# Weighting expert rows in place and summing them by fp32 transposes onto a feature-major residual

## The chip, the core and the metric

The kernel runs on one core of a Trainium2 chip (trn2). The metric is the device time of one execution in microseconds (us); the times below are medians of several executions. TensorE is called PE here, VectorE DVE, ScalarE ACT, GpSimd POOL and SyncE SP, as in the profile.

## What is computed

The reference is two transformer blocks over 512 tokens of 1024 features, batch 1. The change touches only the last layer, the mixture of single-row experts, and the norm behind it:

```python
def peer(hn, w_q, sub_keys, u_emb, v_emb):      # hn: 512 x 1024, normed
    ...                                          # top-k over product keys: 128 experts per token
    u = u_emb[ec]                                # 128 rows of u for each token
    a = jax.nn.gelu(jnp.einsum('nd,nkd->nk', xc, u))
    return jnp.einsum('nk,nkd->nd', gc * a, v_emb[ec])
...
h = h + peer(rmsnorm(h, peer_norm_g), ...)       # h is the residual
return rmsnorm(h, final_norm_g)
```

Each token picks 8 heads x 16 experts. All is fp32.

## The kernel before

Until about 1260 us the kernel runs the two blocks up to the second attention over the memory. Then the expert stage begins and lasts to the end. The 512 tokens are four tiles of 128 tokens, a token on each partition. An "item" is one tile and one head (pair) with its 16 experts; there are 32 items, so 512 "rows" (`N_ROWS`). A row is one gather by POOL (`indirect_dma_start`, L2465): for each of the 128 tokens the 8 KB of one expert, 1024 values of u and 1024 values of v side by side (1 MB in all), into one of the row places of `ROW_KB`. Rows 0 to 69 rotate over 7 places, rows 70 to 204 over 9, the rest over 14. POOL issues a row only when the row that had its place before has been used (`row_used`).

Items alternate between two tiles: 0 and 1 for items 0 to 15, 2 and 3 for items 16 to 31. Rows are worked in batches (`BATCHES`) of two; the last four rows are batches of one. For each batch, in program order on each engine:

- DVE: `dots` (L2305) of each row, 1024 products and their sum against the token's normed features; then a piece of the key selection for the item two ahead (`best_keys`, `best_pairs`, `experts`), then `weigh` (L2314), which multiplies the gelu by the gate.
- ACT: `activate` (L1626), the gelu of the dots; then, after `weigh`, `diagonals` (L1635), which writes one 128x128 diagonal matrix of the weights for each row.
- PE: `weighted_rows` (L1232), two 128x512 fp32 matmuls a row, diagonal times v, summed over a tile's rows in two PSUM banks with tokens on the partitions. Each fp32 matmul stands in the trace as two weight loads and two MATMUL records. Between batches PE has the query and key products for later items (L1201, L1214), and up to batch 80 the second half of the memory attention (`second_half`: L1119, L1129, L1138, L1173).

The residual of a tile is turned to token-major before (`token_major`, L1187, from `X` or `XB`), copied into `HTT` by ACT, and `add_y` adds the two banks at the tile's end. The final norm of tiles 0 and 1 stands in item 20, that of tile 2 in item 31: `square(2)` and its root on ACT behind batch q=2 of the item, `finish` on DVE behind q=4 (q counts the batches of an item; the last item has ten, q=6 to 9 with one row each). Tile 3 is finished behind the last row.

## Time and profile before

| what | value |
|---|---|
| time, median of 3 | 2616.03 us (2614.63 to 2616.11) |
| span of the profiled execution | 2610.4 us |
| time outside that span (median less span) | 5.6 us |
| PE, DVE, ACT busy share of the span | 89%, 55%, 26% |
| mean granted PE clock | 0.966 |
| moved by the gathers | 549.07 MB of 655.09 MB |

The profiled execution's own time is given only by its span, from its first to its last instruction. The median of the runs counts 5.6 us more, which lie before and behind it; a change inside the span moves both alike. Granted clock 1.00 is 2.4 GHz and 0.50 is 1.2 GHz.

### The profile page before, as it was taken

How to read it: one execution, taken by the hardware profiler on the slowest of the kernel's cores; microseconds unless marked ns; L12 is line 12 of the kernel's file. 1: busy time of each engine (PE TensorE's matmuls, PEld its weight loads, DVE VectorE, ACT ScalarE, POOL GpSimd, SP SyncE). 2: the span in 40 equal slices, each digit the busy share in tenths (PEclk: the TensorE clock that was granted, in tenths of full speed). 3: DMA queues.
4: the chain of work that ended last, by engine and by line, in shares of the span. 5: the costliest groups of instructions: out<-in, count | busy, mean ns of one | idle time of the engine just before them, and what ended most of it. 6: DMA issues, size and time to landing. Idle time of an engine off the chain costs nothing.

```text
span 2610.4 us, 23382 instructions
## 1 busy us (share of the span) xinstructions
PE 2315.4 (89%) x7780; PEld 1235.5 (47%) x7780; DVE 1432.9 (55%) x3734; ACT 682.3 (26%) x1633; POOL 606.6 (23%) x566
## 2 busy tenths in 40 slices
PE   7999999999999989899988998898878878788886
PEld 3456554456554465458644444444334333343332
DVE  0010332055540966421776777787777677677775
ACT  2010013126320145412343222233222232222222
POOL 0002000010000000000244434445434444344441
PEclk8999999999999989999999999999999999999989
DMA  8101423100112100140699999999999999999996
GB/s 339 65 33 65 194 101 125 37 28 1 40 65 97 69 33 33 36 175 33 251 406 393 415 421 422 421 411 421 421 421 421 422 421 421 423 421 421 422 421 274
DMA packets 83798, 655.09 MB, mean 251 GB/s; under 512 B 9394, under 2 KB 9682, under 8 KB 11362
## 3 DMA queue, kind: packets, MB, share of 16 engines
q0 software_dynamic: 75760, 549.07, 50.9%
q1 hardware_dynamic: 7922, 104.55, 10.3%
q8 instruction: 64, 1.05, 0.2%
q14 instruction: 52, 0.43, 0.0%
HBM read 651.48 MB, written 2.10 MB: 250 GB/s over the span
## 4 chain that ended last, share of the span: by engine, by line
PE 55%; DMA 32%; DVE 8%; issue 2%; ACT 2%; POOL 0%; SPq 0%; DVEq 0%; POOLq 0%; ACTq 0%; PEldq 0%
DMA arena<-in_peer_uv,newton 30%; PE psum L596 21%; PE psum L1232 10%; PE psum L682 3%; PE psum L1108 2%; DVE arena L2305 2%; DMA arena<-in_weights 2%; PE psum L1173 1%; PE psum L836 1%; PE psum L890 1%; PE psum L1044 1%; DVE arena L2283 1%; PE psum L1201 1%; DVE small L2284 1%; PE psum L844 1%
## 5 line engine op out<-in xcount | busy, mean ns | idle before, releaser
L1232 PE MATMUL psum<-arena 128*128 128x512 f32 x2048 | 966.6, 620 | 212.3 <-ACT arena L1635 209.6
L2305 DVE CUSTOM_DVE_ANT_0 arena<-arena 128x1024 f32<-128x1024 f32 x512 | 620.8, 1224 | 283.6 <-DMA arena<-in_peer_uv,newton 279.9
L2465 POOL DMA_INDIRECT arena<-in_peer_uv,newton x512 | 564.3, 1102 | 834.7 <-PE psum L1232 709.9
L1232 PEld LDWEIGHTS psum<-arena 128*128 128x128 f32 x2048 | 394.0, 198 | 696.4 <-issue 691.8
L596 PE MATMUL psum<-arena 128*128 128x512 f32 (+2 forms) x1440 | 551.2, 544 | 10.6 <-ACT arena L1385 5.2
L596 PEld LDWEIGHTS psum<-arena 128*128 128x128 f32 (+1 forms) x1440 | 271.1, 189 | 287.8 <-issue 276.6
L1317 ACT ACTIVATE arena<-psum 128x512 f32<-128x512 f32 (+10 forms) x316 | 167.3, 546 | 661.4 <-PE psum L596 306.9
L1635 ACT ACTIVATE arena<-ident,newton 128x128 f32<-128x128 f32 x512 | 177.8, 394 | 266.6 <-DVE newton L2314 264.5
L1626 ACT ACTIVATE arena<-arena 128x2 f32<-128x2 f32 (+1 forms) x258 | 52.5, 203 | 659.3 <-DVE arena L2305 659.2
L1201 PE MATMUL psum<-arena 128*128 128x256 f32 x480 | 122.3, 380 | 1.9 <-DMA arena<-in_weights 1.5
L1201 PEld LDWEIGHTS psum<-arena 128*128 128x128 f32 x480 | 91.0, 190 | 63.2 <-issue 54.4
L682 PE MATMUL psum<-arena 128*128 128x512 f32 x192 | 85.2, 606 | 2.6 <-DMA arena<-in_weights 2.3
L2052 DVE SCALAR_TENSOR_TENSOR arena<-arena,vec 128x512 f32<-128x512 f32 x120 | 80.9, 749 | 0.0
L2381 POOL DMA_DIRECT2D arena<-in_sub_keys x1 | 0.5, 534 | 320.7 <-PE psum L1108 320.7
L2314 DVE TENSOR_TENSOR newton<-newton,arena 128x2 f32<-128x2 f32 (+1 forms) x258 | 42.0, 163 | 49.2 <-ACT arena L1626 44.9
L682 PEld LDWEIGHTS psum<-arena 128*128 128x128 f32 x192 | 37.2, 195 | 49.9 <-issue 46.9
L1173 PE MATMUL psum<-arena 128*128 128x256 f32 x256 | 60.4, 379 | 0.3 <-PE psum L1173 0.3
L1883 DVE TENSOR_SCALAR newton<-psum 128x512 f32<-128x512 f32 (+1 forms) x11 | 6.5, 594 | 96.4 <-PE psum L663 88.5
L1108 PE MATMUL psum<-arena 128*128 128x256 f32 x256 | 57.0, 379 | 0.9 <-ACT arena L1317 0.9
L1173 PEld LDWEIGHTS psum<-arena 128*128 128x128 f32 x256 | 48.3, 190 | 18.2 <-issue 13.1
L1108 PEld LDWEIGHTS psum<-arena 128*128 128x128 f32 x256 | 48.4, 190 | 8.2 <-issue 1.7
L2402 POOL TENSOR_TENSOR arena<-arena 128x768 f32<-128x768 f32 x4 | 7.2, 1804 | 193.3 <-ACT arena L1317 193.3
(318 smaller groups left out, 2034.2 us busy)
## 6 DMA issues: line engine op xcount, KB each, us to landing
arena<-in_weights SPq DMA_DIRECT2D x47, 2048.0 KB, 8.6
arena<-in_peer_uv,newton POOLq DMA_INDIRECT x512, 24.9
arena<-in_xin SPq DMA_DIRECT2D x1, 3072.0 KB, 27.8
arena<-in_fnet_w POOLq DMA_DIRECT2D x1, 2048.0 KB, 20.1
arena<-in_cmp_w POOLq DMA_DIRECT2D x1, 2048.0 KB, 7.5
out<-arena SPq DMA_DIRECT2D x4, 512.0 KB, 11.8
arena<-in_pool_band POOLq DMA_DIRECT2D x1, 1280.0 KB, 9.7
arena<-in_dft_l POOLq DMA_DIRECT2D x1, 1028.0 KB, 12.1
```

Of the source, the lines that this page charges most:

```text
L596: ins = mm(bank(j, n, p1=m), w[:, k, 0:m], src[:, k, lo:lo + n], start=(k == 0), stop=(k == kc - 1))
L682: ins = mm(bank(j), H[:, k, t * P:(t + 1) * P], w[:, :, k, :], start=(k == 0), stop=(k == KC - 1))
L1108: ins = mm(bank(j, HL), w[:, c % 4, k, :], HM[:, s, k, :], start=(k == 0), stop=(k == KC - 1))
L1173: ins = mm(bank(j, HL), w[:, c % 4, k, :], MO[:, s, k, :], start=(k == 0), stop=(k == KC - 1))
L1201: ins = mm(bank(j, HL, HL * p), PQW[:, 2 * (hp % 2) + p, k, :], (HA, HB)[s][:, k, :], start=(k == 0), stop=(k == KC - 1))
L1232: ins = mm(bank(j_y[t][q]), DIAG[i % 4], ROW[ROW_PLACE[i]][:, D + 512 * q:D + 512 * q + 512], start=first, stop=last)
L1317: ins = fn(dst, bank(j, n, lo, p0, p1), func)
L1626: fn(x, x, ACT.Gelu_apprx_tanh).then_inc(S["gelu_done"], 1)
L1635: fn(DIAG[i % 4], ident[:, :], ACT.Copy, scale=GATES[:, n, e:e + 1]).then_inc(S["diag_ready"], 1)
L2052: ins = v.scalar_tensor_tensor(out=CACC[:, c, :], in0=src, scalar=w, in1=CACC[:, c, :], op0=ALU.mult, op1=ALU.add)
L2305: v.tensor_tensor_reduce(out=u, in0=u, in1=HNT[ITEM_TILE[i // 16]][:, :], scale=1.0, scalar=0.0, op0=ALU.mult, op1=ALU.add, accum_out=DOTS ...
L2465: g.indirect_dma_start(out=ROW[ROW_PLACE[i]][:, :], out_offset=None, in_=a["peer_uv"], in_offset=bass.IndirectOffsetOnAxis(ap=IDX[:, n, e: ...
```

## The change

ACT no longer makes diagonals. `scale_rows` multiplies the v half of a landed row by its weight in place (128x1024, one instruction a row). PE no longer multiplies by a diagonal: it transposes the weighted row in eight 128x128 pieces, each of which adds onto the same two banks, which are now feature-major. The bank begins with the residual: `seed(t)` writes it by eight 128x128 products with the identity, for tiles 0 and 1 ahead of the first gather, for tiles 2 and 3 at their first row. At a tile's end the two banks are copied out (ACT one, DVE one), transposed back (`turn_sum`) and copied to `HTT`. The residual's own transposes (`j_tx`) and `add_y` are gone. The gather of row 0 waits for the seeds in place of the copied transposes. The work for tile 2's final norm stands later in the last item: `square(2)` behind q=5, `finish` behind q=7. The residual's second half stays in `XB` at 112 KB longer, so the fourteenth row place moves to another slot.

```diff
-ROW_KB = [..., 184, 32, 96, 112]
+ROW_KB = [..., 184, 32, 96, 16 * QUERY_SLOT]
...
+            def seed(t):
+                for m in range(KC):
+                    if m % 4 == 0:
+                        claim(pe, j_y[t][m // 4])
+                    src = X[:, m, t * P:(t + 1) * P] if t < 2 else XB[:, m, (t - 2) * P:(t - 1) * P]
+                    ins = mm(bank(j_y[t][m // 4], P, (m % 4) * P), ident[:, :], src, start=(m % 4 == 0), stop=False)
+                ins.then_inc(S["seeded"], 1)
...
-                    pe.wait_ge(row_full[ROW_PLACE[i]], 16 * ROW_USE[i])
-                    pe.wait_ge(S["diag_ready"], i + 1)
-                    for q in range(2):
-                        ins = mm(bank(j_y[t][q]), DIAG[i % 4], ROW[ROW_PLACE[i]][:, D + 512 * q:D + 512 * q + 512],
-                                 start=first, stop=last)
+                    if t >= 2 and n == TILE_FIRST[t] and e == 0:
+                        seed(t)
+                    pe.wait_ge(S["row_scaled"], i + 1)
+                    for m in range(KC):
+                        ins = mm(bank(j_y[t][m // 4], P, (m % 4) * P), ROW[ROW_PLACE[i]][:, D + m * P:D + (m + 1) * P], ident[:, :],
+                                 start=False, stop=last and m % 4 == 3, is_transpose=True)
...
+            def turn_sum(t, q):
+                read_out(pe, [j_y[t][q]])
+                token_major(j_yt[t][q], HNT[t].rearrange("p (m f) -> p m f", f=P), 4 * q, 0)
...
-            def diagonals(b):
+            def scale_rows(b):
                 act.wait_ge(S["wgt_ready"], b + 1)
                 for i in BATCHES[b]:
-                    if i >= 4:
-                        act.wait_ge(S["row_used"], i - 3)
+                    act.wait_ge(row_full[ROW_PLACE[i]], 16 * ROW_USE[i])
                     n, e = divmod(i, 16)
-                    fn(DIAG[i % 4], ident[:, :], ACT.Copy, scale=GATES[:, n, e:e + 1]).then_inc(S["diag_ready"], 1)
+                    v_row = ROW[ROW_PLACE[i]][:, D:2 * D]
+                    fn(v_row, v_row, ACT.Copy, scale=GATES[:, n, e:e + 1]).then_inc(S["row_scaled"], 1)
...
-                    if (n, q) == (31, 2):
+                    if (n, q) == (31, 5):
                         square(2)
                         roots(2, 3)
...
             fn(spare_col[:, :], eps_col[:, :], ACT.Abs_reciprocal_sqrt)
+            copy_out(j_y[3][0], HNT[3][:, 0:512])
             for q in range(2):
-                act.wait_ge(S["last_sum"], q + 1)
-                fn(JUNK[...], HTT[3][...], ACT.Square, accum_out=last_sq[:, q:q + 1])
+                full(act, j_yt[3][q])
+                if q == 1:
+                    act.wait_ge(S["last_gain"], 1)
+                fn(JUNK[...], bank(j_yt[3][q]), ACT.Square, accum_out=last_sq[:, q:q + 1])
...
-                    if (n, q) == (31, 4):
+                    if (n, q) == (31, 7):
                         finish(1, 2, 3)
...
-            read_out(pool, j_tx[0])
+            pool.wait_ge(S["seeded"], 2)
```

The first place is PE's program from the first scores of the expert stage into its first batches. L1273 and L1282 of before (L1281 and L1290 now) are the first queries and their scores, L1187 transposes, L1225 the seeds, L1108 the memory queries, L1201 and L1214 the query and key products, L1232 (now L1238) the work on the rows.

```order
-L1187 MATMUL psum<-ident,arena 128x128 x28
...
+L1290 MATMUL psum<-arena 128x128 x2
+L1187 MATMUL psum<-ident,arena 128x128 x16
+L1225 MATMUL psum<-arena,ident 128x128 x16
 L1108 MATMUL psum<-arena 128x256 x24
 L1201 MATMUL psum<-arena 128x256 x16
 L1214 MATMUL psum<-arena 128x128 x4
-L1232 MATMUL psum<-arena 128x512 x4
...
+L1238 MATMUL psum<-ident,arena 128x128 x16
```

Sixteen of 32 transposes are gone and 16 seeds stand in their place, ahead of the memory queries; a batch of two rows is 16 small instructions instead of 4 long ones.

The second place is ACT's program from the last batch of two rows (q=5 of item 31) to the end, first before:

```order
L1635 ACTIVATE arena<-ident,newton 128x128 [waits row_used]
L1626 ACTIVATE arena<-arena 128x1 [waits u_dotted]
L1635 ACTIVATE arena<-ident,newton 128x128 [waits row_used,wgt_ready]
L1712 ACT_TABLE_LOAD
L1712 ACTIVATE small<-small 128x1
L1715 ACTIVATE arena,small<-arena 128x512 [waits last_sum]
L1719 ACTIVATE small<-small 128x1 [waits last_sq]
L1715 ACTIVATE arena,small<-arena 128x512 [waits last_sum,last_root]
```

and now (L1652 and L1656 are tile 2's square and root, L1638 the gelu, L1647 the scaled row):

```order
L1647 ACTIVATE arena<-arena,newton 128x1024 [waits row_full1]
L1652 ACTIVATE arena,small<-arena 128x1024 [waits y_free]
L1656 ACT_TABLE_LOAD
L1656 ACTIVATE small<-small 128x1 [waits fin_sq]
L1638 ACT_TABLE_LOAD
L1638 ACTIVATE arena<-arena 128x1 [waits u_dotted]
...
L1727 ACT_TABLE_LOAD
L1727 ACTIVATE small<-small 128x1
L1329 ACTIVATE arena<-psum 128x512 [waits bank_full2]
L1733 ACTIVATE arena,small<-psum 128x512 [waits bank_full2]
L1737 ACTIVATE small<-small 128x1 [waits last_sq]
L1733 ACTIVATE arena,small<-psum 128x512 [waits last_gain,bank_full3,last_root]
```

Tile 2's square, root and the two table loads moved from the stretch of two-row batches to directly ahead of the gelu of the first single row, and a copy of a bank now stands between the last table load and the last squares.

## Rows read from the trace of the kernel before

**Rows 1.** The page: slices of the span, DMA queues, costliest groups.
```profile
DMA  8101423100112100140699999999999999999996
q8 instruction: 64, 1.05, 0.2%
...
L1232 PE MATMUL psum<-arena 128*128 128x512 f32 x2048 | 966.6, 620 | 212.3 <-ACT arena L1635 209.6
L2305 DVE CUSTOM_DVE_ANT_0 arena<-arena 128x1024 f32<-128x1024 f32 x512 | 620.8, 1224 | 283.6 <-DMA arena<-in_peer_uv,newton 279.9
...
L1635 ACT ACTIVATE arena<-ident,newton 128x128 f32<-128x128 f32 x512 | 177.8, 394 | 266.6 <-DVE newton L2314 264.5
```

**Rows 2.** Windows: PE, PEld, DVE, ACT, POOL busy, PE clock, DMA share, GB/s.
```profile
1290.00:1460.00 170.00, 152.35 (x444) 81.89 (x443) 125.32 (x346) 57.58 (x145) 73.24 (x66) 0.97 1.00 402
1460.00:1800.00 340.00, 297.32 (x834) 152.24 (x833) 259.19 (x707) 96.15 (x258) 148.32 (x137) 0.98 1.01 419
1800.00:2580.00 780.00, 633.04 (x1519) 290.79 (x1517) 564.07 (x1504) 205.15 (x552) 333.93 (x302) 0.95 1.01 421
...
2596.00:2600.00 4.00, 2.74 (x7) 1.10 (x7) 1.97 (x5) 1.01 (x4) 0.00 (x0) 1.00 0.05 20
```

**Rows 3.** The gathers, line L2465, of 1290 to 1440 us.
```profile
DMA to landing us min/median/max: 6.9/8.8/14.8
```

**Rows 4.** The same line, 1810 to 2000 us.
```profile
DMA to landing us min/median/max: 22.5/26.4/32.6
```

**Rows 5.** Timeline, start of the stage: start, length, engine, line, count, idle before.
```profile
1244.97 6.49 PE L1273 MATMUL psum<-arena 128*128 128x128 f32 x48
...
1254.71 3.22 PE L1187 MATMUL psum<-ident,arena 128*128 128x128 f32 x28
...
1263.80 1.02 POOL L2465 DMA_INDIRECT arena<-in_peer_uv,newton  x1 [91.94 <-DVE newton L2287]
...
1279.96 0.69 ACT L1635 ACTIVATE arena<-ident,newton 128x128 f32<-128x128 f32 x2 [0.23 <-DVE newton L2314]
```

**Rows 6.** Timeline, one batch of the early stretch.
```profile
1372.19 0.69 ACT L1635 ACTIVATE arena<-ident,newton 128x128 f32<-128x128 f32 x2 [0.23 <-DVE newton L2314]
...
1376.68 3.60 PE L1232 MATMUL psum<-arena 128*128 128x512 f32 x8
...
1378.84 0.94 POOL L2465 DMA_INDIRECT arena<-in_peer_uv,newton  x1 [3.36 <-PE psum L1232]
```

**Rows 7.** Timeline of PE, two transposes in a stretch at clock 0.50.
```profile
936.92 0.70 PE L1016 MATMUL psum<-ident,arena 128*128 128x128 f32 x2 [1.19 <-DVE arena L2126]
```

**Rows 8.** Timeline, the last 35 us.
```profile
2575.95 1.04 ACT L1640 ACTIVATE arena<-arena 128x1024 f32<-128x1024 f32 x1
...
2580.01 0.20 ACT L1626 ACTIVATE arena<-arena 128x2 f32<-128x2 f32 x1
...
2585.10 0.16 DVE L2314 TENSOR_TENSOR newton<-newton,arena 128x2 f32<-128x2 f32 x1 [0.27 <-ACT arena L1626]
...
2587.34 1.22 DVE L2305 CUSTOM_DVE_ANT_0 arena<-arena 128x1024 f32<-128x1024 f32 x1
...
2590.22 0.69 ACT L1635 ACTIVATE arena<-ident,newton 128x128 f32<-128x128 f32 x2 [0.23 <-DVE newton L2314]
...
2594.54 1.23 DVE L2305 CUSTOM_DVE_ANT_0 arena<-arena 128x1024 f32<-128x1024 f32 x1 [1.90 <-DMA arena<-in_peer_uv,newton]
...
2596.04 0.16 DVE L2314 TENSOR_TENSOR newton<-newton,arena 128x1 f32<-128x1 f32 x1 [0.27 <-ACT arena L1626]
...
2601.09 0.16 DVE L2314 TENSOR_TENSOR newton<-newton,arena 128x1 f32<-128x1 f32 x1 [0.27 <-ACT arena L1626]
...
2601.70 1.28 ACT L1712 ACT_TABLE_LOAD   x1
2602.99 0.20 ACT L1712 ACTIVATE small<-small 128x1 f32<-128x1 f32 x1
...
2604.76 0.63 ACT L1715 ACTIVATE arena<-arena 128x512 f32<-128x512 f32 x1
```

More of the change, by code:

```diff
@@ L311, in build @@
         EQ = area(92, 16, 16)
-        DIAG = [area(93 + i / 2, P) for i in range(4)]
         mod_ab = sm(48).rearrange("p (c s) -> p c s", s=2)
@@ L512, in build @@
         j_sc0 = [J.take(1), J.take(2)]
-        j_tx = [[J.take(k) for k in (0, 3, 5, 7)]]
         j_th = [[J.take(k) for k in (4, 6, 0, 3)]]
@@ L516, in build @@
         j_pq = [None, J.take(4)]
-        j_sc = [None, J.take(2)]
-        j_y = [[J.take(2 * (t % 2)), J.take(2 * (t % 2) + 1)] for t in range(4)]
+        j_sc = [None, J.take(6)]
+        j_y, j_yt = [], []
+        for t in range(4):
+            j_y.append([J.take(2 * (t % 2)), J.take(2 * (t % 2) + 1)])
+            j_yt.append([J.take(2 * (t % 2)), J.take(2 * (t % 2) + 1)])
         for hp in range(2, HEADS2):
@@ L526, in build @@
         j_rms_pe.append(J.take(7))
-        j_tx.append([J.take(k) for k in (5, 6, 5, 6)])
         j_th.append([J.take(k) for k in (7, 5, 6, 7)])
@@ L1303, in _ @@
                     weighted_rows(b)
+                    if q == 2 and n - 1 in TILE_LAST:
+                        for half in range(2):
+                            turn_sum(ITEM_TILE[n - 1], half)
                     if n % 2 == 0 and n // 2 + 2 < HEADS2:
@@ L1308, in _ @@
                     second_half(b)
+            for half in range(2):
+                turn_sum(3, half)
         @block.scalar
@@ L1701, in _ @@
                         topk_exp(n + 2)
-                    diagonals(b)
+                    scale_rows(b)
+                    if n - 1 in TILE_LAST and q in (0, 4):
+                        t = ITEM_TILE[n - 1]
+                        if q == 0:
+                            copy_out(j_y[t][0], HNT[t][:, 0:512])
+                        else:
+                            full(act, j_yt[t][0])
+                            freed(fn(HTT[t][:, 0:512], bank(j_yt[t][0]), ACT.Copy), j_yt[t][0])
+                            read_out(act, [j_yt[t][0]])
+                            act.sem_inc(S["y_free"], 1)
                     if n % 2 == 1 and n // 2 + 2 < HEADS2:
@@ L2337, in _ @@
             select(1)
[L2338 removed]
+            read_out(dve, j_th[0])
             for n in range(ITEMS):
@@ L2355, in _ @@
                         finish(0, 0, 2)
-                    if (n, q) == (31, 4):
+                    if (n, q) == (31, 7):
                         finish(1, 2, 3)
                     second_half(b)
-            for q in range(2):
+            sum_out(3)
+            for q in (1, 0):
                 half = slice(512 * q, 512 * q + 512)
-                full(dve, j_y[3][q])
-                v.tensor_tensor(HTT[3][:, half], HTT[3][:, half], bank(j_y[3][q]), ALU.add).then_inc(S["last_sum"], 1)
-            for q in range(2):
-                half = slice(512 * q, 512 * q + 512)
-                dve.wait_ge(S["last_sum"], q + 1)
-                v.tensor_tensor(LAST_G[:, half], HTT[3][:, half], FING[:, half], ALU.mult).then_inc(S["last_gain"], 1)
+                full(dve, j_yt[3][q])
+                if q == 0:
+                    dve.wait_ge(S["last_sq"], 1)
+                v.tensor_tensor(LAST_G[:, half], bank(j_yt[3][q]), FING[:, half], ALU.mult).then_inc(S["last_gain"], 1)
             dve.wait_ge(S["last_root"], 2)
```

62 lines of the change are left out of this document (25 added, 37 removed).

## The prediction, made before the changed kernel ran

> **What bounds the kernel now.** I read the page first. In its second half the DMA engines are 9 tenths busy or more in every full slice [rows 1], and the windows say what that means: from 1800 to 2580 us they move 421 GB/s at a share of 1.01 [rows 2]. That is the expert stage, and it is DMA-bound: a row is 1.05 MB, so 421 GB/s is 2.49 us a row whatever the engines do. PE looks fuller than anything (967 us in L1232 alone), but it sat idle 212 us in front of that line, and DVE idled 280 us waiting for gathers [rows 1].
>
> Then I looked for the places where the stage is not at 421. There are two. From 1290 to 1460 us (7 row places) it moves 402 GB/s [rows 2]. The gathers there land a median 8.8 us after issue [rows 3], against 26.4 us with 14 places [rows 4]: there the queue is short, and POOL issues late because `row_used` comes late. That costs 170 x (421 - 402)/421 = 7.7 us. With 9 places it moves 419: 340 x 2/421 = 1.6 us. The second place is the end: at 2596 to 2600 the DMA share is 0.05 [rows 2], about one engine of 16, which is still bringing the last rows; behind the last landing everything is latency.
>
> So three terms decide: when the gathers start, how much of the 9.3 us of lost transfer comes back, and how long the end takes.
>
> **The change part by part.**
>
> *PE's work on a row.* Now 8 MATMUL records for two rows take 3.60 us, 1.8 a row [rows 6]. The new instruction is the form of L1187: 28 in 3.22 us, 0.115 each [rows 5], so 8 are 0.9 us. PE gets back 0.9 us a row, 460 us of busy time in all. In the steady part this is worth nothing, since the transfer covers both. No row shows a transpose that adds onto a filled bank; between nothing extra and doubled (1.8, as now) I take nothing extra.
>
> *ACT's work on a row.* A diagonal is 0.39 us [rows 1], a pair 0.69 [rows 6]. A 1024-wide pass takes 1.04 and a 512-wide one 0.63 [rows 8], so 512 elements more cost 0.41 and 896 more 0.72. Scaling is 1.11 us a row and 2.13 a pair, 1.44 more in each 5 us. ACT is busy 58 of 170 us in the early stretch [rows 2]; with 34 pairs it is 107 of 170, still no bound, but the next gelu can wait behind it.
>
> *From weigh to a free place, in the early stretch.* With PE free the second row of a pair was ready 0.39 + 3.60, about 4.0 us after weigh; now 2.13 + 0.9, about 3.1. The first row gains nothing (0.4 + 1.8 against 1.1 + 0.9). But PE was not free: in one batch the diagonals are made at 1372.19, PE begins at 1376.68, after scores and queries, and the gather that waits for the first of the rows goes out at 1378.84, with POOL idle 3.36 us before it [rows 6]. PE is busy 152 of 170 us there [rows 2]; 68 rows x 0.9 = 61 us less brings it to 91. That backlog of about 4 us should go, and with it most of the 9.3 us. I take 4 back net: DVE's selection between dots and weigh stays in the loop, ACT's extra passes push some gelus, and the start is later, below. Ends: 9.3 back, or nothing.
>
> *The start.* The first gather goes out at 1263.80, released by DVE's indices [rows 5]. The seeds are 16 products of two records at 6.49/48 = 0.135 us [rows 5]: 4.3 us, in place of 16 transposes (1.8 us), and they wait for ACT to empty banks 0 and 3, some 0.8 us. PE passes them about 3.4 us later than the 1257.9 at which the 28 transposes ended, near 1261.3: before the indices are ready, so the first gather does not move. If the seeds were 3 us longer they would be late, one for one. What does move is the first weighted pair, which stands behind the memory queries and queries on PE and the query and score copies on ACT: from 1279.96 [rows 5] to about 1283.4. The first seven gathers and 2 MB of weights cover that almost; at most 1 us is lost, inside the 4 above.
>
> *The residual.* 32 transposes, 8 copies and 8 adds go; 16 more seeds, 32 back-turns and 16 copies of 0.6 us come, beside the transfer, except for tile 3.
>
> *The end.* Rows land at 2.49 us, and DVE starts the dot of row 509 at 2594.54. Now work it with the new order, from ACT's pair at 2590.22 [rows 8]. Scaling ends at 2592.35. Behind it stand `square(2)`, its root and both table loads, which took 2575.95 to 2580.01, 4.06 us [rows 8]: the gelu of row 508 can begin at 2596.41. DVE waits for it in `weigh` with row 509's dot queued behind; that dot starts at 2596.7 and its weigh comes 1.50 later (2594.54 to 2596.04 [rows 8]), 2598.2. Then `finish` on DVE, 2.24 us (2585.10 to 2587.34 [rows 8]): dot 510 at 2600.45, dot 511 at 2602.05, its weigh at 2603.55 against 2601.09 [rows 8]. That is +2.5 us. Both pieces did lie where two rows a batch gave slack.
>
> Behind that weigh the second 512-wide square began 3.67 us later (2604.76 [rows 8]). Now: scaling 1.30, table load and dummy 1.49, copy of bank 0 0.6, four transposes 0.7, square and its sum 0.85, variance 0.35: 5.3. That is +1.65; from there on the path is the same.
>
> **The clock.** The granted clock is 0.95 in the late window with PE busy 633 of 780 us [rows 2]; the new row work leaves PE idle some 3 us of each 5 in the items without queries. Two transposes at 0.50 took 0.70 us [rows 7], about double. In the steady part 8 of them would be 1.8 us, as now, so it costs only at the end: 0.5 us for the four turns. I take 0.3. The Trainium skill (TensorE: Matmul & The Clock Gate, Part 4) says that transposes do not count as work that raises the clock; by it the end would cost the 0.5 in full.
>
> **Sum.** 2610.4 + 2.5 + 1.65 + 0.3 - 4.0 = 2610.9 in the span; with the 5.6 us outside it 2616.5. Nothing measurable, because gain and loss are of one size.
>
> **Rivals.**
> 1. *The early loss does not come back* (20%). For it: DVE's selection stands in the same loop, and ACT gets 1.44 us a pair. Against it: POOL waited for PE L1232 [rows 6]. Time: 2610.9 + 4.0 + 1.0 for the late start = 2615.9, 2621.5 with what lies outside. Slower; it decides once less than 0.1 us of the late `row_used` is gained.
> 2. *All comes back* (10%): 2610.9 - 5.3 = 2605.6, so 2611.2, faster by 0.2%. Against it: the late start.
> 3. *PE at half clock in the early stretch* (8%). Then a row costs 1.8 us on PE and the second row of a pair is free 2.1 + 1.8 + 0.8 = 4.7 us after weigh, 0.7 later than now. With 7 places that comes back each 7 rows, ten times: 7 us. On top of rival 1 that is 2623 in the span, 2628.5. Against it: the queries and attention products stay there and keep PE at work.
> 4. *More instructions to bring* (6%). PE has 8 more a row, less one wait: 3584 more. The page's instruction queue took 64 packets and 1.05 MB [rows 1], 16 KB each, for 15,560 PE records and its waits: 14 packets more. On one engine at 421/16 = 26.3 GB/s that is 0.62 us each, 9 us if all fall to the engine that lands last: 2625. Against it: 64 packets are 1.05 of 655 MB, and if they spread over the engines the last one sees under 1 us. The Trainium skill (Runtime: NRT & Kernel Launch, Instruction fetch mechanics) gives 256 instructions a block and calls the fetch mostly hidden; by it this is nothing. The trace agrees on the size of a packet.
>
> **How the numbers follow.** The forecast has 56%. It is 2616.5, own range 2612.5 to 2620.5 (1 to 7 us back). For 8 in 10 I reach to rival 1 with a slow clock above, and to rival 2 below: 2611.2 to 2624. 0.2% is 5.2 us, about what a measurement of this kernel can tell: faster (under 2610.8) 8%, slower (over 2621.3) 26%, same 66%.
>
> **What would show it.** Right: POOL's first gather near 1263.8; 1290 to 1460 above 410 GB/s and PE near 90 of 170 us; 421 GB/s from 1800 on; L1238 at about 0.11 us a record; the last dots waiting for ACT, not for DMA, by about 2.5 us; 3.7 growing to 5.3 between the last weigh and the second square. Wrong: a first gather behind the seeds, a GB/s below 421 in the steady part, DVE waiting long for the gelu in every batch, or the last rows landing later than about 2600.

## The result and the profile after

The changed kernel takes 2619.84 us (median of 20, 2616.58 to 2625.23), the kernel before, measured beside it, 2614.59 us (20 runs, 2610.68 to 2618.65). The ratio is 1.0022, 95% interval 1.0016 to 1.0029: slower by 5.7 us, between 4.2 and 7.6 (differences of times are here and below ratio times 2614 us; the medians differ by 5.2). I had predicted 2616.5 us in a range of 2611.2 to 2624.

What lies outside the span is not the 5.6 us that I had taken. Every execution was timed together with its span: the kernel before has 2.2 to 2.5 us outside it, the changed one 1.8. The rest of the 5.6 was the profiled execution itself, which was a short one: its span is 2610.4 us, the others of the same kernel have 2608.3 to 2618.9.

First I cut the stage at instants that both profiles have. Here is the changed kernel's timeline, start and end of the stage:

```profile
1266.28 1.02 POOL L2487 DMA_INDIRECT arena<-in_peer_uv,newton  x1 [91.94 <-DVE newton L2305]
...
1274.01 1.03 POOL L2487 DMA_INDIRECT arena<-in_peer_uv,newton  x1 [2.90 <-PEq L623]
...
1281.22 0.33 SPq L552 DMA_DIRECT2D arena<-in_weights  x1
...
1285.32 2.19 ACT L1647 ACTIVATE arena<-arena,newton 128x1024 f32<-128x1024 f32 x2 [0.23 <-DVE newton L2332]
...
2594.70 2.19 ACT L1647 ACTIVATE arena<-arena,newton 128x1024 f32<-128x1024 f32 x2 [0.23 <-DVE newton L2332]
2595.47 1.22 DVE L2323 CUSTOM_DVE_ANT_0 arena<-arena 128x1024 f32<-128x1024 f32 x1 [0.81 <-DMA arena<-in_peer_uv,newton]
...
2596.79 1.04 ACT L1652 ACTIVATE arena<-arena 128x1024 f32<-128x1024 f32 x1
...
2597.94 1.28 ACT L1656 ACT_TABLE_LOAD   x1
...
2599.55 1.28 ACT L1638 ACT_TABLE_LOAD   x1
2600.84 0.20 ACT L1638 ACTIVATE arena<-arena 128x1 f32<-128x1 f32 x1
2601.08 0.16 DVE L2332 TENSOR_TENSOR newton<-newton,arena 128x1 f32<-128x1 f32 x1 [4.38 <-ACT arena L1638]
...
2607.97 0.16 DVE L2332 TENSOR_TENSOR newton<-newton,arena 128x1 f32<-128x1 f32 x1 [0.27 <-ACT arena L1638]
...
2610.73 0.58 ACT L1329 ACTIVATE arena<-psum 128x512 f32<-128x512 f32 x1
...
2611.74 1.20 PE L1187 MATMUL psum<-ident,arena 128*128 128x128 f32 x8 [0.30 <-PE psum L1238]
...
2613.79 0.60 ACT L1733 ACTIVATE arena<-psum 128x512 f32<-128x512 f32 x1 [0.36 <-DVE arena L2387]
```

The dot that starts at 2595.47 is that of row 508, the last one that waits for its gather. Its counterpart in the timeline of the kernel before:

```profile
2590.98 1.23 DVE L2305 CUSTOM_DVE_ANT_0 arena<-arena 128x1024 f32<-128x1024 f32 x1 [0.80 <-DMA arena<-in_peer_uv,newton]
```

With the first gather, the last weigh and the end of the span ([rows 5, 8] and the span for before), that cuts the stage in three:

| us | before | changed | difference |
|---|---|---|---|
| first gather | 1263.80 | 1266.28 | +2.48 |
| first gather to dot of row 508 (transfer) | 1327.18 | 1329.19 | +2.01 |
| that dot to the last weigh | 10.11 | 12.50 | +2.39 |
| last weigh to the end of the span | 9.31 | 11.53 | +2.22 |

The first line is not the change's doing. It arises ahead of the stage, where both run the same code: the first queries begin at 1244.97 us before ([rows 5]) and at 1247.44 now, and the first gather follows 18.83 and 18.84 us later. The profiles below have this gather anywhere from 1264.17 to 1271.55. Without that line the two differ by 6.6 us; the timed difference is 5.7.

The windows answer to [rows 2], in the same columns:

```profile
1290.00:1460.00 170.00, 118.86 (x698) 105.52 (x699) 124.53 (x345) 105.56 (x147) 66.46 (x63) 0.86 0.99 402
1460.00:1800.00 340.00, 232.07 (x1351) 199.35 (x1348) 256.46 (x705) 192.46 (x252) 146.92 (x137) 0.84 1.01 420
1800.00:2580.00 780.00, 477.31 (x2772) 423.04 (x2772) 562.23 (x1510) 430.23 (x554) 339.74 (x305) 0.81 1.01 421
```

PE's busy time fell everywhere, by a quarter in the last window, and GB/s stands at 402, 420 and 421 against 402, 419 and 421. So the transfer hid what PE gained from 1460 us on, as expected; but where I had looked for the gain, from 1290 to 1460 us, there is none either. That 402 meets 402 hides something, though. The first gathers went out at different times, so I cut the same 170 us at equal distances from the first gather, 26.2 to 60.0 us behind it and on to 196.2 us, first before, then now:

```profile
1290.00:1323.80 33.80, 30.03 (x78) 14.97 (x77) 25.36 (x66) 8.35 (x23) 14.53 (x13) 0.95 1.01 418
1323.80:1460.00 136.20, 122.33 (x367) 66.91 (x366) 99.96 (x281) 49.22 (x122) 58.71 (x53) 0.97 0.99 398
...
1292.48:1326.28 33.80, 22.62 (x132) 20.00 (x133) 23.19 (x63) 17.34 (x23) 12.65 (x12) 0.82 0.96 376
1326.28:1462.48 136.20, 97.81 (x577) 86.65 (x575) 101.58 (x284) 87.32 (x124) 54.31 (x52) 0.87 1.00 408
```

The first stretch lost 42 GB/s and the second gained 10. So a loss at the start stands against a gain behind it. From the page (answers to [rows 1]; in the last lines the columns are busy time, mean ns, idle before them and its releaser):

```profile
q8 instruction: 79, 1.29, 0.2%
...
L1238 PE MATMUL psum<-ident,arena 128*128 128x128 f32 x4096 | 670.7, 330 | 474.2 <-ACT arena L1647 473.0
...
L1647 ACT ACTIVATE arena<-arena,newton 128x1024 f32<-128x1024 f32 x512 | 560.9, 1142 | 261.5 <-DVE newton L2332 261.5
```

PE waits for ACT 473 us in front of the rows, where it waited 210 for the diagonals. And the groups from 1290 to 1460 us, in the same columns, first of the changed kernel:

```profile
L1238 PE MATMUL psum<-ident,arena 128*128 128x128 f32 x508 | 80.6, 323 | 48.5 <-ACT arena L1647 48.4
...
L2487 POOL DMA_INDIRECT arena<-in_peer_uv,newton x63 | 66.5, 1055 | 104.0 <-PE psum L1238 97.7 <-issue 6.4
...
L2332 DVE TENSOR_TENSOR newton<-newton,arena 128x2 f32<-128x2 f32 x31 | 5.1, 165 | 14.5 <-ACT arena L1638 14.0
```

and of the kernel before:

```profile
L1232 PE MATMUL psum<-arena 128*128 128x512 f32 x254 | 118.3, 610 | 17.6 <-ACT arena L1635 17.2 <-PE psum L1201 0.3
...
L2465 POOL DMA_INDIRECT arena<-in_peer_uv,newton x66 | 74.4, 1128 | 99.7 <-PE psum L1232 96.3 <-issue 3.4
...
L2314 DVE TENSOR_TENSOR newton<-newton,arena 128x2 f32<-128x2 f32 x31 | 5.0, 161 | 5.9 <-ACT arena L1626 5.4
```

POOL still stands about 97 us waiting for a row to be used. And DVE, in front of `weigh` (L2332), now waits 14.0 us for the gelu in place of 5.4. That is the new wait: ACT is still scaling the last pair, or has a table load behind the scaling, when the next pair's dots are ready. One stretch of the changed kernel's timeline, beside [rows 6]:

```profile
1378.05 2.19 ACT L1647 ACTIVATE arena<-arena,newton 128x1024 f32<-128x1024 f32 x2 [0.23 <-DVE newton L2332]
...
1381.76 1.91 PE L1238 MATMUL psum<-ident,arena 128*128 128x128 f32 x16
...
1383.07 0.95 POOL L2487 DMA_INDIRECT arena<-in_peer_uv,newton  x1 [2.52 <-PE psum L1238]
...
1389.24 1.28 ACT L1638 ACT_TABLE_LOAD   x1
...
1390.78 0.16 DVE L2332 TENSOR_TENSOR newton<-newton,arena 128x2 f32<-128x2 f32 x1 [3.02 <-ACT arena L1638]
```

From ACT's start on a pair to the gather that its first row frees, 5.02 us pass (6.65 before): here the relief shows. Twelve us on, DVE stands 3.02 us for a gelu. In the kernel before it waits at the same batch too, for the same table loads, but shorter:

```profile
1383.72 0.16 DVE L2314 TENSOR_TENSOR newton<-newton,arena 128x2 f32<-128x2 f32 x1 [1.53 <-ACT arena L1626]
```

The 1.49 us between them are what a scaled pair takes longer than a pair of diagonals (2.19 less 0.69).

### The profile page after: what moved, and what is told of

Its sections match the earlier page's. It is cut to its first block, busy times and chain, and to the rows that moved or that the text cites. A ratio compares the mean times of both kernels' runs of the same rounds, so it can differ in the third digit from the quotient of the medians.

```text
span 2619.5 us, 27095 instructions
## 1 busy us (share of the span) xinstructions
PE 2060.8 (79%) x9892; PEld 1450.4 (55%) x9892; DVE 1428.0 (55%) x3733; ACT 1064.0 (41%) x1632; POOL 603.3 (23%) x566
## 4 chain that ended last, share of the span: by engine, by line
PE 49%; DMA 32%; DVE 10%; ACT 4%; issue 3%; POOL 1%; SPq 0%; DVEq 0%; ACTq 0%; PEldq 0%; POOLq 0%
DMA arena<-in_peer_uv,newton 30%; PE psum L596 21%; PE psum L1238 4%; PE psum L682 3%; DVE arena L2323 3%; ACT arena L1647 2%; PE psum L1108 2%; DMA arena<-in_weights 2%; POOL arena L2487 1%; PE psum L890 1%; PE psum L836 1%; PE psum L1173 1%; PE psum L1044 1%; DVE arena L2301 1%; DVE small L2302 1%
## 5 line engine op out<-in xcount | busy, mean ns | idle before, releaser
L1238 PE MATMUL psum<-ident,arena 128*128 128x128 f32 x4096 | 670.7, 330 | 474.2 <-ACT arena L1647 473.0
L1238 PEld LDWEIGHTS psum<-ident,arena 128*128 128x128 f32 x4096 | 594.3, 173 | 561.0 <-ACT arena L1647 548.5
L1647 ACT ACTIVATE arena<-arena,newton 128x1024 f32<-128x1024 f32 x512 | 560.9, 1142 | 261.5 <-DVE newton L2332 261.5
L1638 ACT ACTIVATE arena<-arena 128x2 f32<-128x2 f32 (+1 forms) x258 | 52.5, 203 | 283.2 <-DVE arena L2323 279.5
L1201 PE MATMUL psum<-arena 128*128 128x256 f32 x480 | 142.6, 428 | 3.2 <-DMA arena<-in_weights 2.7
L1201 PEld LDWEIGHTS psum<-arena 128*128 128x128 f32 x480 | 97.5, 225 | 14.4 <-DMA arena<-in_weights 3.1
L2332 DVE TENSOR_TENSOR newton<-newton,arena 128x2 f32<-128x2 f32 (+1 forms) x258 | 41.9, 162 | 95.1 <-ACT arena L1638 91.0
L682 PE MATMUL psum<-arena 128*128 128x512 f32 x192 | 84.5, 602 | 4.4 <-DMA arena<-in_weights 4.1
L1375 ACT ACTIVATE arena<-arena 128x512 f32<-128x512 f32 (+1 forms) x28 | 14.3, 564 | 141.1 <-DVE arena L1891 141.1
L1173 PE MATMUL psum<-arena 128*128 128x256 f32 x256 | 66.2, 406 | 0.3 <-PE psum L1173 0.3
L682 PEld LDWEIGHTS psum<-arena 128*128 128x128 f32 x192 | 37.0, 194 | 51.3 <-issue 47.1
L1108 PE MATMUL psum<-arena 128*128 128x256 f32 x256 | 57.0, 379 | 1.0 <-ACT arena L1329 1.0
L1173 PEld LDWEIGHTS psum<-arena 128*128 128x128 f32 x256 | 51.0, 210 | 7.1 <-issue 1.0
L1108 PEld LDWEIGHTS psum<-arena 128*128 128x128 f32 x256 | 48.4, 190 | 8.2 <-issue 1.8
```

Source lines behind the costliest of these rows:

```text
L682: ins = mm(bank(j), H[:, k, t * P:(t + 1) * P], w[:, :, k, :], start=(k == 0), stop=(k == KC - 1))
L1108: ins = mm(bank(j, HL), w[:, c % 4, k, :], HM[:, s, k, :], start=(k == 0), stop=(k == KC - 1))
L1173: ins = mm(bank(j, HL), w[:, c % 4, k, :], MO[:, s, k, :], start=(k == 0), stop=(k == KC - 1))
L1201: ins = mm(bank(j, HL, HL * p), PQW[:, 2 * (hp % 2) + p, k, :], (HA, HB)[s][:, k, :], start=(k == 0), stop=(k == KC - 1))
L1238: ins = mm(bank(j_y[t][m // 4], P, (m % 4) * P), ROW[ROW_PLACE[i]][:, D + m * P:D + (m + 1) * P], ident[:, :], start=False, stop=last and ...
L1638: fn(x, x, ACT.Gelu_apprx_tanh).then_inc(S["gelu_done"], 1)
```

## The experiments

The theory after this reading: PE's relief is real, but three things ate it, each a few us: the seeds at the start, ACT's scaling in the stretch with 7 places, and the end. The main rival: the relief itself is worth nothing, because the loop that frees a place runs over DVE and ACT.

**1. Tile 2's final work three batches earlier** (changed kernel; its back-turn and copies move up with it).

```diff
-                    if q == 2 and n - 1 in TILE_LAST:
+                    if q == (1 if n == 31 else 2) and n - 1 in TILE_LAST:
...
-                    if (n, q) == (31, 5):
+                    if (n, q) == (31, 2):
                         square(2)
...
-                    if (n, q) == (31, 7):
+                    if (n, q) == (31, 4):
                         finish(1, 2, 3)
```

> The changed kernel, with tile 2's bank copies, back-turns, square, root and final scaling moved back to batches 0 to 4 of the last item, where two rows a batch arrive. My theory: of the 4.6 us that the end grew in the profile, 2.5 are this placement, so the stretch from the last weigh to the first of the last four rows shrinks, DVE again waits for DMA before the last dots, and the median is 2.5 us below the changed kernel's (about 2.5 to 3 us above the kernel before). Rival (the end is lost to the copy, the turns and the slow clock behind the last row): under 1 us of gain, still 5 above.

Measured: ratio 1.0012 (1.0003 to 1.0021), 2.6 us under the changed kernel, as expected. The intervals of the two overlap, but three runs have this placement (experiments 8 and 11 too) and gave 1.0012, 1.0017 and 1.0012, against 1.0022 and 1.0021 for the two runs of the changed kernel. Its timeline, from row 508's dot to the last weigh:

```profile
2596.60 1.23 DVE L2323 CUSTOM_DVE_ANT_0 arena<-arena 128x1024 f32<-128x1024 f32 x1 [0.75 <-DMA arena<-in_peer_uv,newton]
...
2600.15 1.23 DVE L2323 CUSTOM_DVE_ANT_0 arena<-arena 128x1024 f32<-128x1024 f32 x1 [1.79 <-DMA arena<-in_peer_uv,newton]
...
2605.20 1.23 DVE L2323 CUSTOM_DVE_ANT_0 arena<-arena 128x1024 f32<-128x1024 f32 x1 [0.80 <-DMA arena<-in_peer_uv,newton]
...
2606.71 0.16 DVE L2332 TENSOR_TENSOR newton<-newton,arena 128x1 f32<-128x1 f32 x1 [0.27 <-ACT arena L1638]
```

The last dots wait for the DMA again, and 10.11 us pass, exactly as in the kernel before. The 2.39 us were the placement.

**2. No seeds for tiles 0 and 1** (changed kernel; `seeded` is raised without them).

```diff
             for t in range(2):
-                seed(t)
+                pe.sem_inc(S["seeded"], 1)
...
-                                 start=False, stop=last and m % 4 == 3, is_transpose=True)
+                                 start=begin and m % 4 == 0, stop=last and m % 4 == 3, is_transpose=True)
```

> The changed kernel without the seeds of tiles 0 and 1: the first row of each begins the bank, so the residual is left out of these two tiles. My theory: the seeds hold up PE by 3.8 us, with it the load of the second query weights and POOL's fourth to sixth row places, and rows 9 and 10 then find the DMA queue empty, 3.7 us in the profile. Without them the first weighted pair comes about 15.5 us after the first gather instead of 19, row 10 lands 3 us earlier against the first gather, and most of it stays: 2 to 3.5 us off the changed kernel. Rival (the ring of 7 places levels it out, because later stalls would have taken the time anyway): under 1 us.

**3. The same on top of experiment 1.**

> The changed kernel with tile 2's final work early in the last item, and the residual left out of tiles 0 and 1 (their seeds are not made, the first transposes open the banks; the output lacks it there). Theory: both the end's placement (2 us) and the seeds (3 us) are repaired, what is left is ACT's cost against PE's relief: 2614 to 2616, ratio 1.0000 to 1.0006, 3 us under the kernel with the early end alone (1.0012). Rival (the seeds cost nothing that lasts, since a late start is caught up before 9 places begin): 1.0010 to 1.0014.

Measured: experiment 2 gave 1.0017 (1.0008 to 1.0025), experiment 3 gave 1.0007 (0.9998 to 1.0016): 1.3 us under their partner each time. That is less than the 2 to 3.5 us expected of experiment 2 and just above the range for experiment 3, and neither difference is clear of its noise by itself. By the profiles, first gather to row 508's dot takes 1326.19 and 1324.38 us without seeds; with them it took 1329.19, 1330.46, 1328.66 and 1326.73 in the four profiles with the same code there (mean 1328.8). So a single profile is worth about 2 us either way here, and the seeds cost 1.3 us by the times and 3.5 by the profiles. Both are the price against no seeds at all. The kernel before has 16 transposes in their place, so against it the change loses less: the 2 MB of weights are issued 10.75 us after the first gather without seeds, 12.06 in the kernel before and 14.94 in the changed one.

**4. The kernel before, with PE made late at the start** by 12 idle products.

```diff
                 token_major(j_th[0][m], HA, 4 * (m % 2), m // 2)
+            read_out(pe, [j_sc0[0]])
+            for m in range(12):
+                mm(psum[:, 512:512 + P], ident[:, :], HA[:, m % KC, 0:P], start=True, stop=True)
             for c in range(5, 8):
```

> The kernel before, with one thing added: 12 products with the identity into a free bank, on PE behind the transposes of the normed features and ahead of the memory queries (3.2 us; their result is not used). PE is then as late there as the seeds make it. Theory (a late PE at the start costs its delay nearly one for one, through the second to tenth rows): row 10 lands 3 us later, time 2.5 to 3.5 us above the kernel before, ratio 1.0010 to 1.0013. Rival (the first seven gathers and the weights cover a late start, as I predicted): at most 1 us, ratio 1.0000 to 1.0004; the 3.7 us lost to row 10 in the changed kernel are then ACT's or the seeds' own.

Measured: 1.0014 (1.0005 to 1.0023), 3.7 us; to row 508's dot 1330.18 us, 3.0 more than before. Its timeline:

```profile
1265.70 1.02 POOL L2468 DMA_INDIRECT arena<-in_peer_uv,newton  x1 [91.92 <-DVE newton L2290]
...
1273.24 0.94 POOL L2468 DMA_INDIRECT arena<-in_peer_uv,newton  x1 [2.71 <-PEq L623]
...
1280.45 0.33 SPq L552 DMA_DIRECT2D arena<-in_weights  x1
```

These are the delays of the changed kernel, without any of its new work: the fifth gather waits 2.7 to 2.9 us for PE, at L623, where PE reports a block of weights as used (before, it waited 0.30, and that for POOL's own issue), and the 2 MB of weights are issued 14.75 us after the first gather (14.94 in the changed kernel; 12.06 before). My "at most 1 us" for the start was wrong: even the low end of the interval is above it (1.3 us).

**5. Scaling cut to 128 of 1024 values** (changed kernel; seven eighths of each row stay unweighted, ACT's instruction is as short as a diagonal).

```diff
-                    fn(v_row, v_row, ACT.Copy, scale=GATES[:, n, e:e + 1]).then_inc(S["row_scaled"], 1)
+                    fn(v_row[:, 0:P], v_row[:, 0:P], ACT.Copy, scale=GATES[:, n, e:e + 1]).then_inc(S["row_scaled"], 1)
```

> The changed kernel, but ACT scales only the first 128 of 1024 values of a row, so the weights are left out of the rest. This has PE's relief and the seeds without ACT's cost. My theory: rows are free 0.7 and 1.4 us earlier in a pair, the early stretch gets back 2 to 4 us more than the changed kernel did, and the end is 2 us shorter (a pair, then single rows on ACT): 3 to 5 us below the changed kernel, about level with the kernel before. Rival (ACT is beside the transfer, only the start and the order at the end cost): within 1.5 us of the changed kernel but for the end.

**6. Scaling alone in the kernel before** (PE multiplies by the identity as long as it did by the diagonal).

```diff
-                        ins = mm(bank(j_y[t][q]), DIAG[i % 4], ROW[ROW_PLACE[i]][:, D + 512 * q:D + 512 * q + 512],
+                        ins = mm(bank(j_y[t][q]), ident[:, :], ROW[ROW_PLACE[i]][:, D + 512 * q:D + 512 * q + 512],
...
-                    fn(DIAG[i % 4], ident[:, :], ACT.Copy, scale=GATES[:, n, e:e + 1]).then_inc(S["diag_ready"], 1)
+                    v_row = ROW[ROW_PLACE[i]][:, D:2 * D]
+                    fn(v_row, v_row, ACT.Copy, scale=GATES[:, n, e:e + 1]).then_inc(S["diag_ready"], 1)
```

> The kernel before, with one part of the change: ACT scales the v half of a row in place, and PE multiplies it by the identity with the same two 512-wide matmuls. This has ACT's cost without PE's relief. My theory: in the stretch with 7 row places the second row of a pair is free about 1.4 us later, so the DMA moves about 395 GB/s there in place of 402 and rows 10 to 70 lose 3 to 6 us more; 421 from 1800 us on; the end 0.8 us longer. In all 4 to 7 us above the kernel before. Rival (DVE's selection and the short queue set the early stretch, ACT does not matter): 1 us.

Measured: experiment 5 gave 1.0002 (0.9994 to 1.0011), 5.2 us under the changed kernel; experiment 6 gave 1.0019 (1.0010 to 1.0028), 5.0 us over the kernel before. Both say that ACT's longer pass costs about 5 us, each to within 2 to 3, and both came out as my theory had them. Not all of it lies in the early stretch. In experiment 5's profile row 508's dot comes 5.4 us earlier after the first gather than in the changed kernel's (1323.82 for 1329.19), and the last weigh 1.5 us earlier after that dot (11.02 for 12.50). In experiment 6's profile that dot is 3.3 us later than before (1330.48), the last weigh as before, and the end behind it 0.8 longer (10.11 for 9.31). The early window and the wait of DVE for the gelu, of experiment 5:

```profile
1290.00:1460.00 170.00, 119.30 (x717) 106.59 (x718) 128.41 (x354) 58.89 (x149) 74.26 (x66) 0.84 1.00 411
...
L2332 DVE TENSOR_TENSOR newton<-newton,arena 128x2 f32<-128x2 f32 x32 | 5.2, 161 | 6.2 <-ACT arena L1638 5.6
```

and of experiment 6:

```profile
1290.00:1460.00 170.00, 149.19 (x437) 80.15 (x438) 122.09 (x336) 103.54 (x144) 67.75 (x63) 0.99 0.99 397
...
L2314 DVE TENSOR_TENSOR newton<-newton,arena 128x2 f32<-128x2 f32 x31 | 5.0, 162 | 14.0 <-ACT arena L1626 13.5
```

The wait follows ACT's scaling (5.6 us without it, 13.5 and 14.0 with it), not what PE does. GB/s points the same way: 411 without it and 402 with it in the changed kernel, 402 and 397 in the kernel before. By itself this is weak, since the changed kernel's second profile (experiment 12) has 394 in this window.

**7. All three taken away** (experiments 1, 2 and 5 in one kernel).

> The changed kernel with its three suspected costs taken away together: tile 2's final work early in the last item, no seeds for tiles 0 and 1, and each row scaled only in its first 128 values (the output lacks the residual in half the tiles and the weights in seven eighths of a row). What stays is TensorE's relief and the turn back at the end. Theory (relief of about 7 us is real, and start, ACT and end ate it, each near what was measured for it alone: 1.3 to 3.7, 5.2, 2.6): 2619.8 - 5.2 - 2.6 - 2 = 2610, 3 to 4 us under the kernel before, ratio 0.9980 to 0.9990. Rival (PE's relief is worth nothing, since the loop from weigh to the freed place stands on other engines): what is left is the end's turn back, +2 us, ratio 1.0003 to 1.0010.

Measured: 0.9985 (0.9976 to 0.9994), 3.9 us under the kernel before. Its windows:

```profile
1290.00:1460.00 170.00, 124.02 (x725) 110.77 (x724) 128.01 (x353) 59.35 (x150) 75.45 (x67) 0.85 1.01 414
1460.00:1800.00 340.00, 226.47 (x1345) 199.58 (x1344) 258.38 (x704) 93.94 (x253) 157.12 (x138) 0.84 1.01 421
```

The relief is real: 414 against 402 GB/s, row 508's dot 4.7 us earlier after the first gather than before, and its end is still 1.2 us longer (10.50 against 9.31). The rival falls: what is left is worth about 5 us (3.9 and 1.2). It isn't worth 9, since even here the stretch is not at 421. One thing in it is not the rows' own: without seeds and without the 16 transposes PE is also free earlier at the start than in the kernel before. A pair with the same late start are experiments 4 and 5 (fifth gather at 7.54 and 7.74 us, weights at 14.75 and 14.95 us after the first); they differ in the form of PE's work on a row, and row 508's dot comes 6.4 us earlier with the new one (1323.82 for 1330.18). So by either way the relief is about 5 to 6 us.

The GB/s of the two stretches behind the first gather, read from these profiles as above, put start and ACT apart:

| GB/s | 26.2 to 60.0 us | 60.0 to 196.2 us |
|---|---|---|
| kernel before | 418 | 398 |
| before, PE late (experiment 4) | 399 | 396 |
| before, scaling on ACT (6) | 413 | 392 |
| changed, and with the early end (the profile above, 12, 1, 11) | 376, 385, 382, 383 | 408, 395, 403, 406 |
| changed, no seeds (2, 3) | 421, 420 | 397, 404 |
| changed, short scaling (5) | 385 | 418 |
| all three taken away (7) | 421 | 413 |

The four profiles of the changed form lie 33 to 42 GB/s under the kernel before in the first stretch, and no version without seeds does. Against the 418 before that is about 3 us of transfer (an estimate: 33.8 us, times 36.5 of 418). With PE late in the kernel before, part of the loss comes sooner (365 GB/s in the first 26.2 us, 382 without the delay). In the second stretch the same four spread over 13 GB/s, so only the larger difference there, to the 418 of short scaling, is clear of the spread.

**8. Experiment 1 with seeds of 512 columns** (four wide products in place of sixteen narrow ones):

```diff
-                for m in range(KC):
-                    if m % 4 == 0:
-                        claim(pe, j_y[t][m // 4])
+                for q in range(2):
+                    claim(pe, j_y[t][q])
...
-                    ins = mm(bank(j_y[t][m // 4], P, (m % 4) * P), ident[:, :], src, start=(m % 4 == 0), stop=False)
+                    ins = mm(bank(j_y[t][q]).rearrange("p (a b) -> p a b", b=P), ident[:, :], src, start=True, stop=False)
```

> The changed kernel with tile 2's work moved back and each bank seeded by one 512-wide product in place of four of 128. My theory: PE passes the seeds in about 3.4 us instead of 3.84, so row 10 lands 0.4 to 0.8 us earlier after the first gather (39.5 or less against 39.9), and row 507 up to 0.5. Rival: no change that a profile shows.

**9. The same, with every second row of the first 70 scaled on DVE.**

```diff
+                    for i in BATCHES[b]:
+                        if i < SPLIT_ROWS and i % 2:
+                            dve.wait_ge(S["wgt_ready"], b + 1)
+                            v_row = ROW[ROW_PLACE[i]][:, D:2 * D]
+                            v.tensor_scalar(v_row, v_row, GATES[:, i // 16, i % 16:i % 16 + 1], None, ALU.mult).then_inc(S["row_scaled_dve"], 1)
```

> As the last one, and of rows 0 to 69 DVE scales the second of each pair itself, right behind the weigh, so ACT scales only the first. My theory: the loss in the stretch with 7 row places is ACT's 1.1 us a row between weigh and the transposes; with half of it gone row 70 lands about 196 to 198 us after the first gather instead of 200, and the kernel is level with the one before or up to 2 us faster (0.9992 to 1.0005). Rival (DVE is the tighter engine there, 124 of 170 us busy, and 35 scalings of about 0.9 us push its dots and selection): row 70 lands at 200 or later.

**10. Experiment 1 with each row scaled in two halves**, PE starting behind the first.

```diff
-                    fn(v_row, v_row, ACT.Copy, scale=GATES[:, n, e:e + 1]).then_inc(S["row_scaled"], 1)
+                    for q in range(2):
+                        half = v_row[:, 512 * q:512 * q + 512]
+                        fn(half, half, ACT.Copy, scale=GATES[:, n, e:e + 1]).then_inc(S["row_scaled"], 1)
```

> The changed kernel with tile 2's final work early in the last item, and each row scaled by two ACT instructions of 512 values, PE starting on a half as soon as it is scaled. A row's first transposes start 0.5 us earlier, its last about 0.2 us later, and ACT has about 0.2 us more work a row. Theory A (what ACT costs in the 7-place stretch is its occupancy, which pushes the next gelu and weigh): 1 to 2 us slower than the kernel with the early end alone, ratio 1.0016 to 1.0020. Theory B (it is the latency from weigh to the freed place): PE ends a row 0.3 us earlier, ten turns of the places, 1 to 3 us faster: 1.0002 to 1.0008. Same within 0.0004 of 1.0012 tells neither apart.

Measured: 1.0017 (1.0008 to 1.0026) for the wide seeds, 1.0027 (1.0016 to 1.0038) for the split with DVE, 1.0017 (1.0008 to 1.0026) for the halves. Wide seeds bring nothing that can be told from experiment 1. The split with DVE missed its range (0.9992 to 1.0005) and is the slowest version by the times, though its interval (seven runs) overlaps those of the others. DVE is busy in the early window already (125 of 170 us), and with the scaling 149; that this is the cause is not shown. In its one profile, of the shortest of its runs, DVE waits only 5.3 us for the gelu there and row 508's dot comes at 1327.86 us, no later than in experiment 8 (1327.93). The halves stay open: by time they are nearer to "ACT's occupancy" (1.0016 to 1.0020 expected), and DVE's wait for the gelu rose to 17.3 us in the early window (14.0 in the changed kernel). But their one profile is faster than its partner's up to row 508 (1325.02 against 1328.66, and 1326.73 in experiment 11 with the same code there), which was the mark of the other theory. I can't settle which of ACT's two effects, its occupancy or the later start of PE, is the larger.

**11. Experiment 1 with PE kept at work in the last item** (products with the identity into a free bank between its batches).

```diff
+                    if n == 31 and 2 <= q <= 8:
+                        width = 512 if q < 8 else 256
+                        for r in range(2 if q < 6 else 1):
+                            mm(psum[:, 5 * 512:5 * 512 + width], ident[:, :], HB[:, 0:2, :].rearrange("p a b -> p (a b)")[:, 0:width],
+                               start=True, stop=True)
```

> The changed kernel with tile 2's work moved back as in the run before, and with idle PE filled in the last item: one or two 512-wide fp32 matmuls of the identity into an unused bank behind each batch from q=2 to q=8. My theory: about 1.5 us of the end is PE at 1.2 GHz (eight transposes 1.8 in place of 0.9 us for the last row, and the turns), so the clock is 1.00 in the last 10 us and the end from the landing of row 507 shrinks from 24.6 to about 23.3. Rival (the table load on ACT covers the last row's transposes, and only the turns are on the path): 0.5 us or less.

Measured: 1.0012 (1.0003 to 1.0021), the same as experiment 1. In its timeline the last row and the back-turns run at the full clock:

```profile
2603.37 1.09 PE L1238 MATMUL psum<-ident,arena 128*128 128x128 f32 x8 [0.93 <-ACT arena L1652]
...
2605.46 1.06 PE L1187 MATMUL psum<-ident,arena 128*128 128x128 f32 x8 [1.00 <-ACT arena L1334]
```

and in that of experiment 1 at the half one:

```profile
2608.10 1.97 PE L1238 MATMUL psum<-ident,arena 128*128 128x128 f32 x8 [0.50 <-ACT arena L1647]
...
2610.38 1.79 PE L1187 MATMUL psum<-ident,arena 128*128 128x128 f32 x8 [0.30 <-PE psum L1238]
```

The last weigh to the end of the span took 11.03 us with it and 11.99 without (1.3 less was expected); experiment 8 had 11.12 with no filler. The clock is worth up to 1 us there, in some executions, which the times can't tell.

**12. The changed kernel once more**, beside experiments 8, 9 and 11.

> The changed kernel once more, as the base for the runs beside it: 1.001 to 1.003 of the kernel before; row 507 lands 2 us later after the first gather than before (1326.7 against 1324.7), and the end is 26.5 us behind that landing, within 0.5.

Measured: 1.0021 (1.0012 to 1.0030), 5.5 us: it stands. Its profile, of the longest of its runs (2628.09 us), has the first gather at 1271.18, row 508's dot 1330.46 us after it (3.3 more than before, about 2 was expected), 12.50 us to the last weigh again and 12.16 from there to the end. No version tried with the reference's full computation beats the kernel before; the best are experiments 1 and 11 at 1.0012.

## Why the prediction came out as it did

The time fell inside the range, but that was in part luck. I had forecast 0.5 us more than the kernel before (2616.5 against 2616.03) and 5.7 were measured. The three runs that I started from lay high, their median 1.4 us over that of 20; on the latter my forecast is 2615.1 and my own range of 4 us to either side ends at 2619.1, below the 2619.84 measured. Only the wide range holds it. The measured time is nearer to rival 1 (2621.5). And the 5.6 us outside the span, which went into every sum, are 2.3 by the runs. The step that failed is the early stretch, with the start inside it.

**The early stretch, the step that failed: "I take 4 back net".** I expected the transfer to end 4 us earlier; it ended 2.0 later. Its parts: PE's relief brought 5 to 6 us (experiments 7, 4 and 5), so the backlog was read rightly from [rows 2, 6], though PE gave back less than I took: 0.6 us a row (966.6 to 670.7 us over 512 rows) for 0.9, and 119 of 170 us busy in the early window where I wrote 91. Of the 9.3 us lost I had kept back 5.3 for three things together, DVE's selection, ACT's passes and the start, with a figure only for the start (1 us) and none for "ACT's extra passes push some gelus". The start cost 1.3 to 3.7 us (experiments 2 to 4) and ACT 5 us (experiments 5 and 6), of which 0.8 to 1.5 fall in the end. The error in the working: I priced ACT by its share of the window (107 of 170 us; 105.56 measured) and called it no bound. But here the gelu of the next pair is queued behind the scaling of this one, and DVE's next weigh behind that gelu; what counted was the length of ACT's pass in this chain from the dots to a freed place, not its share.

**The start.** The 3.4 us by which I had PE late came out as 2.9: the memory queries begin 3.16 us ahead of the first gather in place of 6.04. The first gather still went out when DVE's indices were ready, and the first pair was scaled 19.04 us after it (1285.32 - 1266.28) against 16.16 for the first diagonals [rows 5], 2.9 later. What failed is the cover: I counted the landed rows, and not that later gathers and the weights' transfer themselves wait for PE.

**The end** was right: +2.5 predicted and 2.39 measured by the very chain that I named (DVE waits 4.38 us for the gelu behind square, root and two table loads; 12.50 us again in experiment 12), +1.65 and 0.3 for the clock against 2.22. From the last weigh to the second square it took 5.82 us, with 5.3 expected.

**The durations.** A pair is scaled in 2.19 us (2.13), and transposes that add onto a filled bank go at the pace of plain ones where both rows are ready: 16 in 1.91 us, 0.119 each, with 0.115 taken. A row alone takes 1.09, or 1.97 at half clock; that is probably where 0.9 became 0.6.

**The rivals.** Rival 1, no early loss coming back, is what happened (402 against 402 GB/s), but with another inside: a relief and two costs that cancel. Rival 4's size was right (79 instruction packets, 15 more than before, 14 predicted) and no price is seen: 421 GB/s from 1800 us on, and the same 10.11 us for the last rows as before once tile 2's work is out of the way (experiment 1). The Trainium skill (Runtime: NRT & Kernel Launch, Instruction fetch mechanics) calls crossing into the next block of instructions mostly hidden; the trace agrees. Rival 3's clock did fall, to a mean of 0.81 from 0.95 in the late window with PE busy 477 of 780 us; 0.86 in the early one. The steady part didn't notice. The rule of the Trainium skill (TensorE: Matmul & The Clock Gate, Part 4), that transposes don't count as work that raises the clock, does not hold here. In the last 40 us of experiment 1 PE has nothing but transposes. It stood idle for 5.16 us and the clock fell to 0.50; then it worked through 32 of them without a pause, and before their end the clock was at 1.00 again, where it stayed until 2605. The row, and the windows of it:

```profile
2589.49 6.29 PE L1238 MATMUL psum<-ident,arena 128*128 128x128 f32 x32 [5.16 <-ACT arena L1647]
...
2592.00:2594.00 2.00, 2.00 (x11) 2.00 (x10) 2.00 (x2) 1.19 (x2) 0.00 (x0) 0.50 0.09 39
2594.00:2596.00 2.00, 1.77 (x13) 1.53 (x11) 1.59 (x5) 0.31 (x2) 0.00 (x0) 0.80 0.69 272
2596.00:2598.00 2.00, 0.91 (x8) 0.86 (x8) 1.23 (x2) 2.00 (x3) 0.00 (x0) 1.00 0.09 31
```

What goes with the lower mean clock here is that PE idles more: 474 us in front of the rows for 212.

**The sum** as it should have been, from the runs: -5 (relief), +5 (ACT), +1.3 to 3.7 (start), +2.4 (placement), +2.2 (back-turn and last copies): 5.9 to 8.3, with 5.7 timed. It comes out high because ACT's 5 us and the end share 0.8 to 1.5 us, and each term is known only to 2 or 3 us.

## What to carry to other kernels

In a ring of few buffers, don't take an engine's share of busy time for its cost; follow one turn from landing to freed place, and price what is queued behind the longer instruction. Moving work from a loaded engine to an idle one gained nothing here, because the idle one stands in the same chain: 0.6 us less a row on PE and 0.75 more on ACT were each worth about 5 us. When you compare windows of two profiles, cut them at equal distances from an event of the stage, or a shift of the whole stage passes for a change in it. At the start of a stage ask which later transfers wait for the engine that is made late, not only which data is already there.

## What the hardware showed that I had not expected

Eight fp32 128x128 transposes by themselves took 1.09 us at the full clock and 1.97 at the half one, so a row's work on PE at half clock is as long as the two wide fp32 products that it replaced were at the full one (1.8 us): the saving against them is there only while the clock is high, and in the steady part PE ran at a mean of 0.81. And while the clock falls in the new kernel, PE's work elsewhere gets longer too: the 480 records of L1201 took 122.3 us before and 142.6 now (a mean of 380 and 428 ns). Transposes by themselves can bring the clock back: in experiment 1 it rose from 0.50 to 1.00 while PE did nothing else.
